# Rotary queries of a latent-attention layer: halves exchanged by VectorE's writes instead of a permutation product

### What is the reference?

```python
def rope(x, pos):
    ...
    x1, x2 = x[..., :half].astype(F32), x[..., half:].astype(F32)
    return jnp.concatenate([x1 * cos - x2 * sin, x2 * cos + x1 * sin], axis=-1).astype(x.dtype)

def mixer_mla(h, pos0, past_ckv, past_kpe, P):
    ...
    cq = rmsnorm(h @ P['mla_w_dq'], P['mla_g_q'])
    q = (cq @ P['mla_w_uq']).reshape(bsz, L, MLA_HEADS, MLA_NOPE + MLA_ROPE)
    q_nope, q_pe = q[..., :MLA_NOPE], rope(q[..., MLA_NOPE:], pos)
    ...
    q_lat = jnp.einsum('blhd,rhd->blhr', q_nope, P['mla_w_uk'])
```

### What does the change do?

The tiles are taken in the order head 0, head 1, rotary, and the banks stay as they were by place in the order. The permutation product, its semaphore and `rotate` in this stage go. VectorE instead multiplies each quarter of the rotary tile by the sine of its own rows and writes the result to the partner's quarter, then multiplies by the cosine and subtracts. The samples' latent queries go to bank 4 instead of the end of bank 1, so the third tile no longer waits for their copy, and their products wait for the second tile's copy.

```diff
-        QBANK, QTILE = (6, 2, 0), (0, 2 * 4, 4)
+        QBANK, QTILE = (6, 2, 0), (0, 4, 2 * 4)
...
                     for c in range(3):
                         pe.wait_ge(p_qc, n * 3 + (c + 1))
-                        if c == 2:
-                            pe.wait_ge(p_qlt, n + 1)
...
-                    pe.wait_ge(p_qp, n + 1)
+                    ukt = W[:, slot, 20 * P:24 * P].rearrange("p (a b) -> p a b", a=2)
                     pe.wait_ge(p_qc, n * 3 + 5)
-                    product(4, [const("perm")], [QR]).then_inc(p_perm, 1)
-                    ukt = W[:, slot, 20 * P:24 * P].rearrange("p (a b) -> p a b", a=2)
-                    pe.wait_ge(p_qc, n * 3 + 6)
+                    pe.wait_ge(p_qlt, n + 1)
                     for hh in range(2):
                         for r in range(RC):
-                            last = pe.matmul(PS[:, 1, 3 * P + (hh * 2 + r) * NB:3 * P + (hh * 2 + r + 1) * NB],
+                            last = pe.matmul(PS[:, 4, (hh * 2 + r) * NB:(hh * 2 + r + 1) * NB],
...
-                        if c == 1:
+                        if c == 2:
                             act.wait_ge(p_qp, n + 1)
-                        dst = QR if c == 1 else OC[:, i * 4 + (jj * 2 + c // 2), :]
+                        dst = QR if c == 2 else OC[:, i * 4 + (jj * 2 + c), :]
...
-                    dve.wait_ge(p_perm, n + 1)
-                    rotate(QPE[:, n, :], 4).then_inc(p_qp, 1)
+                    dve.wait_ge(p_qc, i * 6 + (jj * 3 + 6))
+                    for row in range(0, P, QR_):
+                        own, partner = slice(row, row + QR_), slice(row ^ QR_, (row ^ QR_) + QR_)
+                        tt(TMP[partner, :], QR[own, :], const("sin")[own, :], ALU.mult)
+                    tt(QPE[:, n, :], QR, const("cos"), ALU.mult)
+                    dve.drain()
+                    tt(QPE[:, n, :], QPE[:, n, :], TMP, ALU.subtract).then_inc(p_qp, 1)
                     dve.drain()
...
-                                    PS[:, 1, 3 * P:3 * P + 4 * NB].rearrange("p (h r b) -> p h r b", h=2, r=RC))\
+                                    PS[:, 4, 0:4 * NB].rearrange("p (h r b) -> p h r b", h=2, r=RC))\
```

More of the change, by code:

```diff
@@ L519, in build_program @@
         p_qc = sem("p_qc")
-        p_perm = sem("p_perm")
         p_qp = sem("p_qp")
```

### What did one profiled run look like?

How to read it: one execution, slowest core, us unless ns; L and a number is a source line. 1 busy time by engine, 2 the same in 40 slices (tenths; PEclk the granted TensorE clock), 3 DMA queues, 4 the chain that set the end, 5 groups by cost and what they waited for, 6 DMA issues and landing times.

```text
span 3001.0 us, 61100 instructions
## 1 busy us (share of the span) xinstructions
PE 2808.9 (94%) x24568; PEld 2351.8 (78%) x24568; DVE 1485.8 (50%) x2934; ACT 1368.6 (46%) x2100; POOL 44.7 (1%) x78
## 2 busy tenths in 40 slices
PE   6999997888889989999999999999989999999997
PEld 3899885777767868789988899888856667789996
DVE  1544327787858774544424544323336544544433
ACT  2434336555635444633435434344445545543443
POOL 0000000000010000000000000000000000000000
PEclk7999999898989999999999999999999999999998
DMA  6223442212212224222343223441346445322221
GB/s 243 85 93 111 167 162 75 84 65 78 86 68 74 89 101 189 78 99 91 123 183 123 71 98 112 167 156 66 135 155 186 150 147 200 113 85 89 98 97 67
DMA packets 58283, 349.37 MB, mean 116 GB/s; under 512 B 7537, under 2 KB 7874, under 8 KB 28578
## 3 DMA queue, kind: packets, MB, share of 16 engines
q1 hardware_dynamic: 52274, 322.85, 30.3%
q0 software_dynamic: 5872, 24.59, 2.3%
HBM read 334.96 MB, written 12.45 MB: 116 GB/s over the span
## 4 chain that ended last, share of the span: by engine, by line
PE 77%; ACT 8%; DVE 7%; issue 3%; DVEq 2%; DMA 2%; PEldq 0%; ACTq 0%; SPq 0%; POOL 0%; PEld 0%
PE PS L956 55%; PE PS L934 3%; PE PS L970 2%; PE PS L883 2%; PE PS L994 1%; PE PS L915 1%; PE PS L1414 1%; PE PS L890 1%; PE PS L978 1%; DMA weight_ring<-in_mla_pairs 1%; PE PS L1459 1%; PE PS L1349 1%; PE PS L1168 1%; ACT sub_out L1850 1%; ACT hgrn_w_hi L1644 1%
## 5 line engine op out<-in xcount | busy, mean ns | idle before, releaser
L2207 DVE TENSOR_TENSOR w_rest<-weight_ring,w_hi 128x1024 bf16<-128x1024 f32 (+1 forms) x268 | 320.8, 1197 | 856.9 <-ACT w_hi L1644 856.7
L1644 ACT ACTIVATE w_hi<-weight_ring 128x1024 fp32r<-128x1024 f32 (+1 forms) x284 | 294.8, 1038 | 889.0 <-PE PS L956 886.2
L956 PE MATMUL PS<-hid_hi,w_hi 128*128 128x260 f32 x2432 | 326.9, 286 | 0.0
L956 PEld LDWEIGHTS PS<-hid_hi,w_hi 128*128 128x128 f32 x2432 | 299.2, 188 | 2.3
L956 PE MATMUL PS<-hid_rest,w_bf 128*128 128x260 bf16 x2432 | 298.4, 274 | 0.0
L956 PE MATMUL PS<-hid_bf,w_rest 128*128 128x260 bf16 x2432 | 296.6, 274 | 0.0
L1645 ACT ACTIVATE w_bf<-weight_ring 128x1024 bf16<-128x1024 f32 (+1 forms) x284 | 289.6, 1020 | 0.0
L956 PEld LDWEIGHTS PS<-hid_bf,w_rest 128*128 128x128 bf16 x2432 | 235.6, 97 | 36.5
L956 PEld LDWEIGHTS PS<-hid_rest,w_bf 128*128 128x128 bf16 x2432 | 223.9, 97 | 38.6
L956 PE MATMUL PS<-gu_hi,w_hi 128*128 128x260 f32 x1232 | 168.7, 288 | 0.0
L956 PEld LDWEIGHTS PS<-gu_hi,w_hi 128*128 128x128 f32 x1232 | 152.8, 188 | 14.1 <-issue 11.2
(11 more groups left out here) (501 smaller groups left out, 4555.4 us busy)
## 6 DMA issues: line engine op xcount, KB each, us to landing
weight_ring<-in_ffn_gu SPq DMA_DIRECT2D x88, 1024.0 KB, 4.8
ada_chunks<-in_ada_w SPq DMA_DIRECT2D x40, 1536.0 KB, 6.6
weight_ring<-in_ffn_wd SPq DMA_DIRECT2D x32, 1408.0 KB, 6.1
weight_ring<-in_w_hgrn SPq DMA_DIRECT2D x16, 1024.0 KB, 4.9
weight_ring<-in_ada_w SPq DMA_DIRECT2D x8, 1536.0 KB, 8.0
weight_ring<-in_w_ssm SPq DMA_DIRECT2D x8, 1536.0 KB, 6.8
weight_ring<-in_mla_pairs SPq DMA_DIRECT2D x8, 1536.0 KB, 6.6
ada_chunks<-in_pages SPq DMA_DIRECT2D x40, 288.0 KB, 3.2
```

The source lines that it names most:

```text
L956: last = pe.matmul(PS[:, bank + hf, 0:HT], w[:, k * P:(k + 1) * P], x[:, first + k, hf * HT:(hf + 1) * HT], start=start and w is w_hi and ...
L1644: act.activation(hi, src, ACT.Copy).then_inc(w_hi_ready, 1)
L2207: tt(WL_[:, buf, 0:n], W[:, slot, j * DC * P:j * DC * P + n], WH[:, buf, 0:n].bitcast(F32), ALU.subtract).then_inc(w_rest_ready, 1)
```

### What were the times without the change?

| | before |
|---|---|
| median time | 2997.33 us |
| the profiled execution, its own time | 3002.59 us |
| its span | 3001.0 us |
| TensorE (PE) busy | 2808.9 us, 94% |
| VectorE (DVE) busy | 1485.8 us, 50% |
| ScalarE (ACT) busy | 1368.6 us, 46% |
| granted TensorE clock, mean | 0.966 |

### What was predicted before the run?

The prediction took a chain through the weight loads, not TensorE, to bound the query projection. Loads 2.3 us later gave 11.5 us over five intervals, plus about 1.5 and 1 to 2: about 14 us, or 3011 us, range 3004 to 3021.

### What happened to the run time?

Slower: a run takes 0.59% more time than it did.

The changed kernel takes 3013.94 us (median of nine runs, 3008.88 to 3022.70) against 2997.33 us (nine runs). The ratio is 1.0059, with a 95% interval of 1.0046 to 1.0072: 14 to 22 us slower. The profiled execution has its own time of 3013.94 us and a span of 3012.4 us, where the one before had 3002.59 and 3001.0 us.

The account below looks back on a forecast made before the run.

Parts of the forecast that it names:

- a chain through the loads: In the query projection, weight loads run one after another: 4.92 us of work until the slot is freed, then 6.39 us of transfer.
- 2.3 us later for each load: In the query projection, each weight load comes 2.3 us later, from a later rotation start and three more VectorE operations.
- The later start of the rotation, behind the cut: ScalarE's rotary copy stands behind the next load's cut, so VectorE starts some 1.7 us after arrival instead of 1.31.
- The three more operations: Six VectorE operations replace three in the rotation; three more pipelined ones cost 1.9 us, with no gain from 32 partitions.
- Five intervals: Five intervals between weight loads in the query projection, each 2.3 us longer, give 11.5 us.
- The first load: The first delayed load of the query projection adds about 1.5 us.
- The last pair: In the last pair of heads the second tile's rest is ready later, which may hold TensorE up by 1 to 2 us.
- The strongest way to the other side: Quarter operations or transfers so short that TensorE's order sets the time: some 1.7 us off eight times, 2984 us; faster: 0.08.

### Why was the prediction right?

The prediction was 3011 us, in a range of 3004 to 3021; the measured median is 3013.94 us.

**The main cause.** The change put three more VectorE operations between the arrival of one weight load and the freeing of the slot for the next one, so the loads of the stage that projects the queries arrive 13.53 us apart instead of 11.06. With one sine product in place of the four quarter products, and all else of the change left in (so without the exchange of halves), the kernel took 0.9990 of the time before (0.9974 to 1.0006): the loss was gone. The change itself takes 1.0059. In that run the new tile order, with the permutation product gone, shows no cost, but beside the three operations it adds to them: with these and the old order the kernel took 1.0024 (1.0011 to 1.0036). The share of the order is open, 3.05 of the stage's 15.31 us by one profiled execution of each, and some 10 us by the ratios of the whole kernel.

**That TensorE does not set the stage's time, but a chain through the loads.** This held. TensorE's product with the permutation (1.04 us a pair) went away, and the stage grew from 85.52 to 100.83 us. With the slot freed ahead of the rotation TensorE waited 0.2 us for loads in the stage instead of 12.8. Taking away TensorE's other new wait alone, that for the second tile's rest (the part of the weights that VectorE cuts, behind the rotation in its list), gave 1.0067 (1.0049 to 1.0084), no gain; but moving that rest also put 0.7 us more of work between each arrival and the freeing. More direct is the trace of the change: the loads come 13.43 and 13.56 us apart where the granted clock was 0.87, and 13.42 to 13.62 us where it was 1.00, so slower products on TensorE do not set the spacing.

**The terms of the sum.** The forecast was 2.3 us later for each load; by the traces the work from arrival to free slot went from about 4.9 to 7.51 us, 2.6 us more, and the transfers were a little shorter (6.0 against 6.2 us in the mean), so that arrivals came 2.47 us later each.

- The later start of the rotation, behind the cut: 0.36 us more (1.31 to 1.67), as forecast.
- The three more operations: forecast 1.9 us, measured 2.2 (from the rotation's start to the free slot, 3.61 before and 5.84 after). The price was taken from whole-tile operations, which follow one another every 0.62 us; the quarters came every 0.71 us.
- Five intervals: 11.5 us forecast, 12.35 measured (5 x 2.47). The first load: 1.5 forecast, 1.23 measured. The last pair: 1 to 2 forecast, 1.73 measured. The three make the stage's 15.31 us, where 14 were forecast.
- The agreement in the last pair is luck. Its term was TensorE's wait for the second tile's rest, and that wait came, 1.60 us. But TensorE also began this pair 2.03 us sooner after the load (0.68 us instead of 2.71), so that its third tile was copied 0.24 us sooner, not later; the 1.73 us are made by the longer rotation behind that copy, 1.97 us more, which the forecast did not count for this pair.

That an operation on 32 partitions is as long as one on 128 was a guess from a 64-partition row of 688 ns; the quarters took 694 ns in the median.

**What the prediction left out.** It named the late rest only as a price of the last pair. It is more: freeing the slot early alone brought only part of the loss back (1.0030, 1.0013 to 1.0046), because TensorE then waited 14.7 us for that rest, up to 2.2 us a time, and the granted clock behind such a wait was 0.57 over 3 us, mostly the lower of its levels (1.2 instead of 2.4 GHz). Only when slot and rest were both taken out from behind the rotation did the kernel run under the time before, at 0.9971 (0.9957 to 0.9985), with a pair in 9.3 us. The strongest way to the other side, TensorE's list alone setting the time at about 2984 us, was thus a real state of this stage (the kernel then took 2990.65 us), but the change as made does not reach it.

The forecast rested on each engine taking its list in order. The Trainium skill says so in "PSUM — Partial Sum Buffer", section "Engine vs sequencer instructions": the queues of ScalarE and VectorE are strictly first in, first out. The traces agree: ScalarE's rotary copy, whose product was done at 2135.51 us, started at 2138.82, behind the cut that had waited 4.28 us for its load.

### What carries over to other kernels?

Work moved off the busiest engine can cost more than it saves if it lands between a buffer's last read and the signal that frees it. In one pair of the changed kernel, TensorE's last product from the slot ended at about 2136.3 us, and the slot was freed at 2145.28, behind the rotation. Put the signal that frees a slot, and what other engines wait for next, ahead of long work that needs neither: with the rotation ahead of both the stage was 15.31 us longer than in the kernel before, and with both ahead of the same rotation it was 9.82 us shorter than there.

To find such a chain, follow what the freeing of the slot waited for. Here it is work of ScalarE and VectorE that starts with the arrival of a load (7.51 us), and ScalarE in turn waits 25.5 us in the stage for loads. That this work and the transfer add up to the spacing of arrivals (7.51 + 6.0 and 13.5 us) proves nothing by itself, since one begins where the other ends: they add up as well (3.07 + 6.27 and 9.34 us) in the kernel with slot and rest ahead of the rotation, where TensorE sets the pace and ScalarE waits 3.2 us for loads.

### What did the runs show of the hardware?

- A VectorE product of 32x520 fp32 took 694 ns in the median and one of 128x520 took 701 ns. Splitting this product by partitions divided no time.
- The quarter products followed each other every 0.71 us, whole-tile products every 0.62 us. The Trainium skill gives a rule that fits, in "VectorE: DVE Perf Modes", section "Two Vector instructions with no wait between them": an instruction whose input or output starts in another group of 32 partitions than the one before is held until all earlier ones have finished. The spacings agree with it; no run here separates it from other reasons.
- TensorE's granted clock fell behind waits of about 2 us: in the changed kernel, behind a wait of 2.03 us that ended at 2124.90, it was 0.50 from 2126.5 to 2129.5, 1.2 instead of 2.4 GHz; it was 1.00 over the stage before, whose waits were no longer than 1.9 us. Not every such wait was followed by a fall: behind another wait of 2.03 us in the same kernel, from 2152 to 2158, the clock stayed at 1.00.
